# Five moves in a two-layer encoder kernel: eviction, second x tile, last-head turn, last gates, and the f16 parts of Wout

**Profile.** How to read it: one execution, slowest core, us unless ns; L and a number is a source line. 1 busy time by engine, 2 the same in 40 slices (tenths; PEclk the granted TensorE clock), 3 DMA queues, 4 the chain that set the end, 5 groups by cost and what they waited for, 6 DMA issues and landing times.

```text
span 2227.6 us, 40522 instructions
## 1 busy us (share of the span) xinstructions
PE 1984.4 (89%) x15994; PEld 1179.1 (53%) x15994; DVE 1588.0 (71%) x2634; ACT 1027.2 (46%) x2110; POOL 845.7 (38%) x1343
## 2 busy tenths in 40 slices
PE   4888998998799999999898899879878999999987
PEld 1445554454556565656554555445445565556554
DVE  4668766596877777777755776648678777777774
ACT  1224345344555555555522434525365555555553
POOL 0663240395522233133145533119742332233220
PEclk8999999999999999999999999989999999999998
DMA  9812134561534343443481001346144334443443
GB/s 326 321 48 74 60 105 163 193 224 35 131 77 84 81 80 77 86 86 67 89 321 61 13 34 50 123 169 252 55 115 97 84 77 88 94 86 77 86 86 86
DMA packets 344752, 248.48 MB, mean 112 GB/s; under 512 B 273418, under 2 KB 299120, under 8 KB 344564
## 3 DMA queue, kind: packets, MB, share of 16 engines
q1 hardware_dynamic: 344566, 245.91, 40.3%
HBM read 130.50 MB, written 39.88 MB: 76 GB/s over the span
## 4 chain that ended last, share of the span: by engine, by line
PE 56%; DVE 21%; DMA 13%; ACT 5%; issue 3%; SPq 2%; POOL 1%; DVEq 0%; ACTq 0%; POOLq 0%
PE psum L739 28%; DMA region<-hT 10%; PE psum L730 6%; PE psum L732 6%; PE psum L731 6%; PE psum L721 5%; PE psum L972 5%; DVE nmax L1374 3%; DVE hT L1397 2%; DVE hT L1080 2%; DVE region L1390 2%; DMA hT<-h_transposed 2%; ACT hT L1626 1%; DVE region L1325 1%; ACT region L1601 1%
## 5 line engine op out<-in xcount | busy, mean ns | idle before, releaser
L1374 DVE TENSOR_REDUCE nmax<-psum 128x1 f32<-128x1024 f32 (+1 forms) x384 | 398.6, 1038 | 20.7 <-PE psum L739 19.0
L721 PE MATMUL psum<-ident,region 128*128 128x128 f32 (+2 forms) x2200 | 314.4, 282 | 64.3 <-ACT region L1620 18.7
L721 PEld LDWEIGHTS psum<-ident,region 128*128 128x128 f32 (+2 forms) x2200 | 248.8, 142 | 117.0 <-issue 57.1
L1632 ACT ACTIVATE PT_next<-psum 128x512 f16<-128x512 f32 x256 | 140.4, 593 | 310.5 <-PE psum L721 310.2
L739 PE MATMUL psum<-KTa,region 96*128 96x512 f16 x960 | 247.1, 390 | 20.8 <-DVE region L1258 13.4
L1689 POOL TENSOR_TENSOR region<-region,rope_sb 128x64 f32<-128x64 f32 (+3 forms) x384 | 163.0, 445 | 269.2 <-DVE region L1330 259.2
L739 PE MATMUL psum<-Wq,hT 128*128 128x512 f32 (+1 forms) x512 | 202.6, 542 | 0.0
L730 PE MATMUL psum<-Wq,hT 128*128 128x512 f16 (+1 forms) x512 | 181.7, 355 | 16.0 <-DVE region L1343 9.0
L1390 DVE TENSOR_TENSOR PT_next<-psum,PT_next 128x512 f16<-128x512 f32 x256 | 164.3, 683 | 38.7 <-ACT PT_next L1632 38.5
L739 PE MATMUL psum<-KTb,region 128*128 128x512 f16 x640 | 171.6, 383 | 18.2 <-ACT xn L1620 12.8
L1397 DVE TENSOR_TENSOR hT<-xn,hT 128x1024 f16<-128x1024 f32 x112 | 148.7, 1327 | 46.7 <-ACT hT L1626 45.8
(11 more groups left out here) (202 smaller groups left out, 3890.8 us busy)
## 6 DMA issues: line engine op xcount, KB each, us to landing
w_in_parts<-parts SPq DMA_DIRECT2D x28, 512.0 KB, 2.8
Wq<-w_in_parts SPq DMA_DIRECT2D x16, 896.0 KB, 7.0
Wq<-in_w_in SPq DMA_DIRECT2D x6, 2048.0 KB, 14.9
hT<-h_transposed SPq DMA_DIRECT2D x24, 512.0 KB, 4.3
Va<-in_w_ada SPq DMA_DIRECT2D x12, 1024.0 KB, 5.4
Wout<-in_w_out SPq DMA_DIRECT2D x4, 2048.0 KB, 10.5
h_transposed<-parts SPq DMA_DIRECT2D x16, 512.0 KB, 2.9
Wout<-in_w_out SPq DMA_DIRECT2D x16, 512.0 KB, 4.8
```

What stands on the lines that cost most here:

```text
L721: return nc.tensor.transpose(out, in_, ident[0:n, 0:n])
L1374: last = nc.vector.reduce_max(nmax[:, h:h + 1], scores_buf(h, S), AX_X, negate=True)
L1632: nc.scalar.activation(pt(h, S, 0, 4 * c)[:, 0:4, :], psum[:, turn_bank(S, h, c), :].rearrange("p (c n) -> p c n", c=4), ACT.Copy).then_in ...
```

**Starting point.**

| | us |
|---|---|
| median of 3 runs | 2233.83 |
| the profiled execution, its own time | 2229.66 |
| its span | 2227.6 |
| TensorE busy (89% of the span) | 1984.4 |
| VectorE busy (71%) | 1588.0 |
| ScalarE busy (46%) | 1027.2 |
| GpSimd busy (38%) | 845.7 |
| stretch 402 to 505 (key stage of q = 1): TensorE busy of 103.00 | 98.91 |
| stretch 505 to 600 (drain and first query tile of q = 1): TensorE busy of 95.00 | 72.51 |
| stretch 600 to 1105 (the other query tiles of q = 1): TensorE busy of 505.00 | 481.38 |
| stretch 1580 to 1680 (drain and first query tile of q = 3): TensorE busy of 100.00 | 75.76 |

**Task.**

```python
def mixer_layer(x, c, ...):                     # DEPTH = 2 layers, D_MODEL = 1024
    shift, scale, gate = split(silu(c) @ w_ada + b_ada)
    h = rms_norm(x, g_norm) * (1 + scale) + shift
    q_lat, kv_lat, k_rope, z_a, q_b, k_b, v_b, z_b = split(h @ w_in)
    # group A: 8 latent-attention heads; group B: 8 query heads over 2 key heads
    oa = attention(rotated qa from q_lat, ka and va from kv_lat)
    ob = attention(axial_rotate(rms_norm(q_b)), axial_rotate(rms_norm(k_b)), v_b)
    out = concat(oa * silu(z_a), ob * silu(z_b)) @ w_out
    return x + gate * out
# run on two requests: x_prompt (512 tokens) and x_sample (1024 tokens); a final rms_norm
```

**Change tried.**

- ScalarE evicts the first half of each transposed x tile in the key stage (`h^T0`, four activations, ahead of its squares of the same step), VectorE the second half only (`h^T1`); a new semaphore `h_first` tells of ScalarE's half.
- For q = 1 and q = 3 the second x tile is squared and scaled in slots 9 to 11 of the last tile of the instance before, instead of at the start of the instance.
- Head 14 of the last tile for r = 1 is turned by TensorE and moved by ScalarE and VectorE, instead of by the transposing DMA.
- The last tile's gates for heads 8 to 15 are made by VectorE after the tile loop (with `reciprocal`), instead of by GpSimd (with `pow`).
- The f16 parts of Wout chunk k are written straight into the place of chunk k-2; chunks 0 and 1 are still staged and carried by a DMA, into the places of chunks 6 and 7.

```diff
@@ -258,6 +258,13 @@
         Wout_parts = Wout[:, :, :].rearrange("p k n -> p (k n)").bitcast(F16).rearrange("p (k n) -> p k n", k=KD)
+
+        def out_home(k):
+            return (k - 2) % KD
+
+        def out_split(k):
+            return parts[:, k, :] if k < 2 else Wout_parts[:, out_home(k), :]
+
         yT_parts = region2[:, at - D:at].bitcast(F16).rearrange("p (a k n) -> p a k n", a=2, k=KD)
...
@@ -386,15 +393,21 @@
+        LAST_EVEN = 2 * HEADS - 2
+
+        def by_rows(q, i, h):
+
+            return inst[q][1] and h % 2 == 0 and (i, h) != (tiles[q] - 1, LAST_EVEN)
+
         def turned(q, i, h):
...
             if inst[q][1]:
-                return tr_before[q] + trounds[q] * (HEADS * i + (h + 1) // 2)
+                return tr_before[q] + trounds[q] * (HEADS * i + (h + 1) // 2 + (i == tiles[q] - 1 and h >= LAST_EVEN))
             return tr_before[q] + trounds[q] * heads(0, i, h)
...
-            return HEADS * (kept_before[q] + i) + h // 2 + 1
+            return HEADS * (kept_before[q] + i) - q // 2 + h // 2 + 1
...
@@ -409,6 +422,14 @@
             return bass.ds(i * P, P)
+
+        def second_early(q):
+
+            return q % 2
+
+        def first_halves(q, t):
+
+            return before[q] - q + t
...
@@ -437,13 +458,15 @@
-            def keep_h(r, t, odd, n):
+            def keep_h(r, t, odd, n, q=None):
...
                     sp.wait_ge(s["mm_free"], n)
+                    if t:
+                        sp.wait_ge(s["h_first"], first_halves(q, t))
                     rows = hT[:, odd, :, :].rearrange("p k n -> p (k n)")
...
@@ -466,8 +489,8 @@
             def keep_out(k):
-                sp.wait_ge(s["out_low"], KD * l + k + 1)
-                sp.dma_start(Wout_parts[:, k, :], parts[:, k % 2, :]).then_inc(s[f"out_moved{k % 2}"], 16)
+                sp.wait_ge(s["out_low"], KD * l + out_home(k) + 1)
+                sp.dma_start(Wout_parts[:, out_home(k), :], out_split(k)).then_inc(s[f"out_moved{k}"], 16)
...
@@ -665,7 +688,7 @@
                     for h, names in enumerate(completed(first, last, q == 0, r)):
-                        if r and h % 2 == 0:
+                        if by_rows(q, i, h):
                             turn_rows(h, i)
...
@@ -676,8 +699,8 @@
                             keep_w(W_SPLIT_SLOTS.index((i, h - 1)))
-                        if r and first and h - 3 in GATE_SLOTS:
-                            keep_out(GATE_SLOTS.index(h - 3))
+                        if r and first and h - 3 in GATE_SLOTS[KD - 2:]:
+                            keep_out(GATE_SLOTS.index(h - 3) - (KD - 2))
...
@@ -898,9 +922,9 @@
                                 for odd in (0, 1):
-                                    pe.wait_ge(s[f"out_moved{odd}"], 16 * KD // 2 * (l + 1))
-                            last = product3(ps, yT_parts, lambda k: Wout_parts[:, k, c * BANK:(c + 1) * BANK],
-                                            lambda k: Wout_parts[:, k, D + c * BANK:D + (c + 1) * BANK], half)
+                                    pe.wait_ge(s[f"out_moved{odd}"], 16 * (l + 1))
+                            last = product3(ps, yT_parts, lambda k: Wout_parts[:, out_home(k), c * BANK:(c + 1) * BANK],
+                                            lambda k: Wout_parts[:, out_home(k), D + c * BANK:D + (c + 1) * BANK], half)
                         else:
...
@@ -960,7 +984,7 @@
                     g = (head - HEADS) // 4
-                    by_dma = r and h % 2 == 0
+                    by_dma = by_rows(q, i, h)
                     if by_dma:
...
@@ -992,6 +1016,8 @@
                             mix(h - 1, i)
+                        if r and last and h == LAST_EVEN:
+                            turn(h, i)
                         for name in after_mix:
...
@@ -1230,8 +1256,8 @@
                         dve.wait_ge(s["out_high"], KD * l + k + 1)
-                        nc.vector.scalar_tensor_tensor(out=parts[:, k % 2, D:2 * D], in0=Wout[:, k, :], scalar=out_scale[:, l:l + 1],
-                                                       in1=parts[:, k % 2, 0:D], op0=ALU.mult, op1=ALU.subtract) \
+                        nc.vector.scalar_tensor_tensor(out=out_split(k)[:, D:2 * D], in0=Wout[:, k, :], scalar=out_scale[:, l:l + 1],
+                                                       in1=out_split(k)[:, 0:D], op0=ALU.mult, op1=ALU.subtract) \
                             .then_inc(s["out_low"], 1)
...
@@ -1265,11 +1291,20 @@
                         n, ps = rounds.now(), psum[:, bank, :]
-                        dve.wait_ge(s["mm_ready"], n + 1)
+                        if name != "h^T0":
+                            dve.wait_ge(s["mm_ready"], n + 1)
                         c = int(name[-1]) if name[-1] in "01" else 0
                         old = 1 - odd
-                        if name in ("h^T0", "h^T1"):
-                            last = modulate(m, ps, c, t, old)
+                        if name == "h^T0":
+
+                            rounds.step()
+                            continue
+                        if name == "h^T1":
+                            if r == 0:
+                                wait(dve, f"h_stored{old}", 8 * (b0 + t - old))
+                            modulate(m, ps, c, t, old).then_inc(s["mm_free"], 2)
+                            rounds.step()
+                            continue
                         elif name == "kv":
...
@@ -1396,6 +1431,18 @@
+                def last_gates(i):
+
+                    inv = rsum[:, 1, :]
+                    half = G[:, MIX:2 * MIX].rearrange("p (h d) -> p h d", h=HEADS)
+                    dve.wait_ge(s["exp_done"], heads(b0, i, 15))
+                    then(nc.vector.tensor_tensor(inv, sums[:, 8:16], v_scale2[:, q, 1:2].broadcast_to([P, HEADS]), ALU.mult))
+                    if r:
+                        then(nc.vector.tensor_scalar(inv, inv, y_scale[:, 0:1], None, ALU.mult))
+                    then(nc.vector.reciprocal(inv, inv))
+                    nc.vector.tensor_tensor(half, half, inv.unsqueeze(2).broadcast_to([P, HEADS, VD]), ALU.mult) \
+                        .then_inc(s["gate_ready"], 1)
+
                 def outputs(a, i):
...
@@ -1436,6 +1483,8 @@
                                 next_max(h, i, last)
+                            if last and h == LAST_EVEN:
+                                move_pt(h, i, (0, 1))
                         if h == HEADS:
...
@@ -1443,7 +1492,8 @@
                         if r and h % 2 and h + 1 < 2 * HEADS:
-                            row_low(h + 1, i)
+                            if by_rows(q, i, h + 1):
+                                row_low(h + 1, i)
                         elif r and h % 2 and not last:
...
@@ -1464,6 +1514,7 @@
                 over_tiles(NT, tile)
+                last_gates(NT - 1)
                 outputs(1, NT - 1)
...
@@ -1513,8 +1564,10 @@
                 def key_step(i, odd):
-                    for name, t, bank in key_rounds(i, NT):
+                    todo = list(key_rounds(i, NT))
+                    for name, t, bank in todo:
                         at[name] = rounds.step()
+                    for name, t, bank in sorted(todo, key=lambda round: round[0] != "h^T0"):
                         if name == "kv":
...
@@ -1524,6 +1577,16 @@
                             last.then_inc(s["kv_squared"], 1)
+
+                        if name == "h^T0":
+                            m = 2 * l + r
+                            act.wait_ge(s["mm_ready"], at[name])
+                            if r == 0:
+                                wait(act, f"h_stored{1 - odd}", 8 * (b0 + t - (1 - odd)))
+                            for k in range(4):
+                                last = nc.scalar.activation(hT[:, 1 - odd, k, :], psum[:, bank, k * P:(k + 1) * P], ACT.Identity,
+                                                            scale=gs[:, m, k:k + 1], bias=cols[:, 16 * m + k:16 * m + k + 1])
+                            last.then_inc(s["h_first"], 1)
...
@@ -1573,9 +1637,10 @@
                             act.wait_ge(s[f"h_stored{k}"], 8 * (b0 + NT))
-                        wait(act, f"out_moved{k % 2}", 16 * (KD // 2 * l + k // 2))
+                        if k > 1:
+                            act.wait_ge(s["out_low"], KD * l + out_home(k) + 1)
                         act.wait_ge(s["out_gated"], KD * l + k + 1)
-                        nc.scalar.activation(parts[:, k % 2, 0:D], Wout[:, k, :], ACT.Copy, scale=out_scale[:, l:l + 1]) \
+                        nc.scalar.activation(out_split(k)[:, 0:D], Wout[:, k, :], ACT.Copy, scale=out_scale[:, l:l + 1]) \
                             .then_inc(s["out_high"], 1)
...
@@ -1613,13 +1678,13 @@
                     else:
-                        wait(act, "tr_ready", turned(q, i, h - 1 - short))
+                        wait(act, "tr_ready", turned(q, i, h - 2))
                     if h % HEADS == 0:
...
```

(31 more changed lines are left out.)

**After the run.** Change in run time: -1.2%.

The changed kernel takes 2207.4 us (median of 4 runs, 2203.75 to 2209.36) where the kernel before, in the same comparison, takes 2233.49 us (median of 4, 2231.52 to 2234.62). The ratio is 0.9882, 95% interval 0.9865 to 0.9899: 26 us faster. The profiled execution of the changed kernel is the slowest of its four, 2209.36 us, so the two traces show only 20.0 us of it (spans 2227.6 and 2207.6 us).

The account below looks back on a forecast made before the run. TensorE, busy 89% of the span, was taken to bound each instance's long middle, with gains at the seams. 7 + 9 + 2.5 + 3 + 3 = 24.5 us, less 2.5 us, gave 2233.8 - 22 = 2212 us, range 2200 to 2224 us.

Parts of the forecast that it names:

- the parts of Wout: First query tiles of q = 1 and q = 3: six of eight carries go, other waits take over part; 9 us for both.
- the key steps: Weight load's 0.92 us wait for the modulation, mostly covered by matmuls: about 0.15 us in some twenty steps, 3 us.
- the tails: Instance ends: head 14 turned on TensorE saves 2.5 us at two long ones; VectorE's gates save 3 us at two short.
- the 2.5 us that were taken off for waits elsewhere: Deduction from the 24.5 us sum of gains, for waits that come back elsewhere in the kernel: 2.5 us.
- The second x tile at q = 3: Start of q = 3: tile ready beforehand removes TensorE's 5.38 us gap and part of the slow start, 7 us; q = 1 nothing.
- The rival: Key steps: GpSimd starts later, paces each about 1 us longer; its gating eats the Wout gain: 2240 us; slower, chance 0.04.

**Why the prediction was right, and where it was not.**

The instances are q = 0 to 3: two layers, each with the short request (q = 0 and 2) and then the long one (q = 1 and 3).

**Direction and size.** 2212 us was forecast, 2200 to 2224 us as the range, and 2207.4 us was measured. The time fell where TensorE waits at the seams, and not in TensorE's work: 1984.4 us busy before, 1980.3 us after. That the total came so close is luck in part: the traces give 5.9 us more than forecast for the parts of Wout and 1.1 us more for the key steps, and 4.3 us less for the tails. Against the 2.5 us that were taken off for waits elsewhere stand 2.2 us lost ahead of q = 1 (besides a tail) and 4.1 us in later tiles of q = 3, which have another reason (below).

**The main cause: the parts of Wout written in place.** Before, the two f16 parts of each chunk of Wout were written into a staging buffer of two slots and carried back by a DMA, eight in each long instance; now six of the eight are written where they stay. This was put at 9 us, as the chain's waits for the staging DMA less what other waits would take over. It is the term that was most under-sized. In the traces it is 14.9 us (from the first load of h to the fourth in the first long instance, and to the third in the second, the time was 214.36 and 145.01 us before and is 208.31 and 136.20 us after), and with the staging put back alone the kernel took 2219.33 us, 0.995 of the kernel before where the whole change has 0.9882: 15 us. The wrong step was that ScalarE's and VectorE's remaining work on the parts would keep a good share: the chain of the kernel before has four pieces of carries, 14.7 us, and about all of that went. ScalarE waited 17.4 us for the carries before, and waits 4.2 us for VectorE's parts at the same work after.

A second cost of the carries was missed in the sum, though the prediction said that they share a queue with the transposing DMAs. The carry of a chunk waits in SyncE's queue until VectorE has written the low part, and the transposing DMA of the next even head waits behind it, although its own rows are ready, 1.8 us at the first one in q = 1. Behind the carry it also takes longer from issue to landing, 4.9 to 6.9 us instead of mostly 4.2 to 4.3 us. Six copies of the same size in each long instance, put at the places of the carries while the parts stayed in place, gave back 6.6 of the 14.9 us (4.4 us against the slowest comparable trace); the same copies issued two slots later gave nothing back (208.27 and 136.82 us, ratio 0.9878). So some 7 us were the place of the carries ahead of the transposing DMAs, and not their bytes. Whether the wait in the queue or the slower landing made more of it is not shown, as the later copies removed both. The other 8 us fit ScalarE's wait for a free staging slot, but that is read from the traces; no run took that wait away alone.

The Trainium skill, "DMA: Bandwidth & Descriptors", section "Issuing engines are not separate DMA queues", says that DMAs of all engines end on the same 16 DMA engines, and that issuing from several saves only sequencer time, "which is usually small relative to the DMA itself". For the carries the trace agrees: each took 0.46 to 0.59 us of the queue and 2.9 to 5.7 us from issue to landing. For the transposing DMAs right behind them it does not: 3.2 to 3.6 us of the queue, 4.9 to 6.9 us to landing.

**The second x tile at q = 3.** Forecast 7 us, a gap of 5.38 us and a slow start. Measured 7.3 us between the two traces, 7.1 us with this move undone alone, and 0.9923 of the kernel before then. The step was right, with the granted clock's share of it too: TensorE no longer stands idle for 5.38 us before its eight transposes, the granted clock from there to the first kv eviction is 1.00 instead of 0.72, and the transposes went from 1.94 to 1.04 us and the kv product from 7.45 to 5.75 us. What the prediction did not have is that this gain leans on the eviction on ScalarE: with the early tile and the parts in place but the evictions left on VectorE, TensorE waited 3.39 instead of 2.23 us before the next key product, which took 7.55 instead of 5.86 us. From the last turn of q = 2 to the second kv eviction of q = 3 that kernel saved 3.9 of the 7.3 us, and the eviction on ScalarE with the tile late 0.2 us. In q = 1 the move brought nothing, as said.

**The key steps.** Forecast 3 us in twenty steps, 0.15 us each. Measured 0.36 us each in the steady steps (9.80 to 9.44 us), 4.1 us in the 17 steps of q = 1, 2 and 3 together. The wait of 0.92 us for the modulation went, and more of it lay in the open than was thought. For q = 0 nothing can be said: its key stage, from first to last kv eviction, took 41.0 us instead of 39.1 us in this pair of traces, but between 38.3 and 41.2 us in six traces with the moved eviction, and 39.1 and 40.0 us in two without it.

**The tails (the ends of the instances).** Forecast 2.5 us for turning head 14 on TensorE and 3 us for the gates on VectorE; this step failed. At the ends of the long instances the time from TensorE's turn after head 13's product to the last turn went from 8.43 to 8.22 us and from 8.46 to 8.22 us: 0.45 us in all. The transposing DMA's wait of 3.24 us is gone, but VectorE now moves head 14's turned parts, splits the y of group A, makes the gates (four instructions, 1.4 us) and multiplies, all in a row, and TensorE waits 2.92 us for it. With the gates given back to GpSimd in q = 0 and q = 1 (one run) the wait is 1.49 us at the end of q = 1 and the 8.22 us are 6.79 us: the turn gains 1.6 us when the gates do not eat it. At the ends of the short instances the prediction took the wait of q = 2 for both. In q = 2 the gates came late from GpSimd because it had first waited for the final norm, and TensorE's wait fell from 5.31 to 3.45 us. In q = 0 there is no final norm, GpSimd had the gates ready, and the same move made the wait longer, 2.29 to 3.45 us; given back, it is 2.29 us again. All four tails together brought 1.2 us instead of 5.5 us.

**The other side.** The rival said that ScalarE's half of the eviction would make GpSimd pace the key step, 1 us longer, and that GpSimd's gating would eat the gain in the Wout chunks. Half of the first came true: the chain now runs through GpSimd in the key stages (GpSimd has 1% of the whole chain before, 5% after). But GpSimd is busy 8.65 us of a step of 9.44 us, and TensorE 9.43 us, so the step did not get longer. The second did not happen, as the 14.9 us show.

**What stays open.** The medians differ by 26.1 us and the profiled spans by 20.0 us. The 4 us lost in five later tiles of q = 3 are in code that did not change, and go with TensorE's granted clock: 379.71 us at 0.99 in the changed kernel, 375.64 us at 1.00 before, and in the six other traces 374.84 to 375.94 us at 0.99 to 1.00 and 378.31 and 378.91 us at 0.98. Why the clock is granted less in some executions there is not shown. The three smaller moves together are worth 0.0021 of the time by the runs (0.9903 with the two large moves only), with intervals that overlap; the traces say 4 us in the key stages and 1 us in the tails.

**What to carry to other kernels.**

A DMA that waits on a semaphore holds back everything behind it in the queue of its engine, and what is issued right behind it can land later too; price it by what stands behind it and by its wait, not by its bytes alone. A slot of staging can be saved altogether when the source chunk, once used, is as large as the result. And when a piece of work is moved off a late engine, look up in every instance whether it was late there, and what the new engine has to do in the same stretch.

**What the runs showed that was not expected.**

A copy of 512 KB to device memory, twelve times in the kernel, cost nothing that could be measured when issued late (ratio 0.9878 against 0.9882 without them), and some 7 us when issued right ahead of the transposing DMAs, while its source was being written. The early x tile and the eviction of the transposed tiles on two engines were worth 7.3 us together at the start of q = 3, 3.9 us with the tile alone and 0.2 us with the eviction alone. ScalarE takes 1.51 us for four evictions of 128x128 f32 from PSUM, VectorE 1.36 us for its four, so halving the work between the two took 1.27 us off VectorE's 2.63 us in each step, of which 0.36 us reached the end.
